# Layer 1's attention: one maximum and one reciprocal instruction for both softmax maps of a query block

## The diff under test

The eight PSUM banks become one tensor, of which the banks are views. In layer 1 the maximum instruction reads both score maps of a unit, in two neighbouring banks, and writes both maxima; it waits for both score matmuls. Both exponentials then wait for this one instruction. The two reciprocals become one over two columns of the statistics. Layer 0, with one map, issues the same instructions in number and size.

```diff
-        bank = [nc.alloc_psum_tensor(f"bank{b}", [P, NB], f32) for b in range(8)]
+        banks = nc.alloc_psum_tensor("banks", [P, 8, NB], f32)
+        bank = [banks[:, b, :] for b in range(8)]
...
                         for m in range(maps):
-                            act.wait_ge(S["negmax"], maps * u + m + 1)
+                            act.wait_ge(S["negmax"], u + 1)
...
-                            for m in range(maps):
-                                dve.wait_ge(S["score_full"], maps * u + m + 1)
-                                b = bank[(2 * u + m) % 4] if maps == 2 else bank[u % 4]
-                                nc.vector.tensor_reduce(stat[:, m, u:u + 1], b[:, 0:nk], AX, ALU.max,
-                                                        negate=True).then_inc(S["negmax"], 1)
+                            dve.wait_ge(S["score_full"], maps * (u + 1))
+                            b0 = 2 * u % 4 if maps == 2 else u % 4
+                            nc.vector.tensor_reduce(stat[:, 0:maps, u], banks[:, b0:b0 + maps, 0:nk], AX, ALU.max,
+                                                    negate=True).then_inc(S["negmax"], 1)
...
-                        for m in range(maps):
-                            ins = nc.vector.reciprocal(stat[:, 4 + m, w:w + 1], stat[:, 2 + m, w:w + 1])
-                        link(ins)
+                        link(nc.vector.reciprocal(stat[:, 4:4 + maps, w], stat[:, 2:2 + maps, w]))
```

## The program it belongs to

```python
def attend(q1, q2, k, v):
    s1 = jnp.einsum("bhqd,bhld->bhql", q1, k[0]).astype(jnp.float32) * scale
    s2 = jnp.einsum("bhqd,bhld->bhql", q2, k[1]).astype(jnp.float32) * scale
    p = _softmax32(s1) - lam * _softmax32(s2)
    return jnp.einsum("bhql,bhle->bhqe", p.astype(v.dtype), v)

def finish(o):
    return _merge_heads(rms_norm(o, subln) * (1.0 - lam_init)) @ w_o
```

## Baseline

| what | value |
|---|---|
| time, median of three runs | 2795.26 us |
| time of the profiled execution | 2795.81 us |
| its span | 2794.0 us |
| TensorE busy, of the span | 2551.6 us (91%) |
| VectorE busy, of the span | 1745.5 us (62%) |
| stretch 915.8 to 1008.3 us (layer 1's attention) | 92.5 us |
| in it, TensorE, VectorE, ScalarE busy | 76.97, 77.41, 64.09 us |
| in it, mean granted TensorE clock | 0.87 of full |

### Its profile

The page is one execution under the profiler, slowest core; times in us unless marked ns, Lnnn a source line. Parts: engine busy times, 40 slices in busy tenths (PEclk is TensorE's granted clock), DMA queues, the critical chain, the costliest instruction groups (busy, mean ns, idle before and its releaser), DMA issues.

```text
span 2794.0 us, 37371 instructions
## 1 busy us (share of the span) xinstructions
PE 2551.6 (91%) x14154; PEld 2071.7 (74%) x14154; DVE 1745.5 (62%) x2438; ACT 1354.7 (48%) x2390; POOL 466.0 (17%) x443
## 2 busy tenths in 40 slices
PE   5988899999999889999999986788999999777997
PEld 3754787777789468777788875567777788755997
DVE  5665677774444767777534368867777534456875
ACT  5566455553342656555425345536555424255663
POOL 0000221110100013111102056623111101101111
PEclk9989999999999899999999998889999999898998
DMA  6610446653232013565433210013565434512563
GB/s 227 189 46 8 140 132 180 181 172 106 78 99 89 10 38 91 174 180 173 136 98 92 79 51 1 1 38 91 175 180 173 136 98 95 129 34 61 167 177 117
DMA packets 451409, 310.38 MB, mean 111 GB/s; under 512 B 24144, under 2 KB 401024, under 8 KB 451232
## 3 DMA queue, kind: packets, MB, share of 16 engines
q1 hardware_dynamic: 448896, 307.39, 37.9%
q10 hardware_dynamic: 2336, 0.61, 0.1%
HBM read 306.91 MB, written 1.05 MB: 110 GB/s over the span
## 4 chain that ended last, share of the span: by engine, by line
PE 78%; DVE 9%; ACT 6%; issue 4%; DMA 2%; SPq 1%; POOL 0%; ACTq 0%; DVEq 0%; POOLq 0%
PE bank L1458 64%; PE bank L1508 5%; PE bank L1635 2%; PE bank L1676 2%; PE bank L1648 1%; DVE slab_lo L865 1%; DMA slab_raw<-in_mod_w 1%; ACT slab_hi L426 1%; DMA slab_raw<-in_d_w_qkv 1%; ACT p L612 1%; DVE stat L1091 1%; DVE scores L1204 1%; DVE masked L1198 1%; ACT pt L624 1%; ACT hb L441 1%
## 5 line engine op out<-in xcount | busy, mean ns | idle before, releaser
L865 DVE TENSOR_TENSOR slab_lo<-slab_raw,slab_hi 128x1024 fp32r<-128x1024 f32 (+1 forms) x580 | 752.5, 1314 | 413.1 <-ACT slab_hi L426 411.5
L1458 PE MATMUL bank<-h_hi,slab_hi 128*128 128x512 f32 (+1 forms) x2416 | 845.3, 350 | 44.8 <-DVE slab_lo L865 28.9
L1458 PE MATMUL bank<-h_lo,slab_hi 128*128 128x512 f32 (+1 forms) x2416 | 836.5, 346 | 0.0
L1458 PE MATMUL bank<-h_hi,slab_lo 128*128 128x512 f32 (+1 forms) x2416 | 835.5, 346 | 0.0
L426 ACT ACTIVATE slab_hi<-slab_raw 128x1024 fp32r<-128x1024 f32 (+1 forms) x580 | 591.1, 1039 | 338.6 <-PE bank L1458 294.9
L1458 PEld LDWEIGHTS bank<-h_hi,slab_hi 128*128 128x128 f32 x2416 | 465.1, 193 | 116.5 <-issue 47.8
L1458 PEld LDWEIGHTS bank<-h_lo,slab_hi 128*128 128x128 f32 x2416 | 465.4, 193 | 54.8 <-issue 0.8
L1458 PEld LDWEIGHTS bank<-h_hi,slab_lo 128*128 128x128 f32 x2416 | 465.0, 192 | 54.9
L832 ACT ACTIVATE conv<-bank,prm 128x512 f32<-128x512 f32 (+1 forms) x176 | 127.5, 725 | 433.6 <-PE bank L1458 433.6
L1449 POOL TENSOR_TENSOR g<-conv,conv 128x512 f32<-128x512 f32 (+1 forms) x88 | 148.0, 1682 | 827.6 <-DVE conv L1332 690.7
L1458 PE MATMUL bank<-g_hi,slab_hi 128*128 128x512 f32 (+1 forms) x770 | 269.0, 349 | 2.1 <-ACT res_t L477 2.1
(11 more groups left out here) (214 smaller groups left out, 3317.0 us busy)
## 6 DMA issues: line engine op xcount, KB each, us to landing
slab_raw<-in_mod_w SPq DMA_DIRECT2D x192, 512.0 KB, 3.8
slab_raw<-in_ffn_w_up SPq DMA_DIRECT2D x176, 512.0 KB, 4.4
slab_raw<-in_ffn_w_down SPq DMA_DIRECT2D x64, 512.0 KB, 3.8
slab_raw<-in_ffn_w_down SPq DMA_DIRECT2D x32, 384.0 KB, 3.4
slab_raw<-in_b_w_qkv SPq DMA_DIRECT2D x24, 512.0 KB, 3.7
slab_raw<-in_c_w_in SPq DMA_DIRECT2D x24, 512.0 KB, 3.8
slab_raw<-in_d_w_qkv SPq DMA_DIRECT2D x24, 512.0 KB, 7.4
slab_raw<-in_a_w_qkv SPq DMA_DIRECT2D x12, 512.0 KB, 5.0
```

Source lines behind the costliest of these rows:

```text
L865: nc.vector.tensor_tensor(wlo[slot][:, 0:w], raw[slot][:, 0:w], whi[slot][:, 0:w].bitcast(f32), ALU.subtract).then_inc(s_lo, 1)
L1458: ins = mm(out, l, r, start=first and n == 0, stop=last and n == 2)
```

## Measured

The edit hardly moved the run time (+0.26%).

The changed kernel takes 2799.89 us (median of 21 runs, 2797.11 to 2808.90); the kernel before took 2793.42 us (median of 21 runs, 2790.10 to 2798.83). The ratio is 1.0026, with a 95% interval of 1.0019 to 1.0033: slower by 7.3 us, 5.3 to 9.2 us (the means stand 7.24 us apart, the medians 6.47 us). The profiled execution of the changed kernel took 2808.90 us, the longest of its 21, so its span stands 13.1 us above that of before, and not all of that is the change.

A forecast was written before the change was run, and what follows sets the result against it. Layer 1's attention was taken as bound by a ring through VectorE, ScalarE and TensorE. Six heads' 4.8 us plus about 1 us for the first two made 5.8 us of loss: 2801.0 us, range 2796.5 to 2805.

The forecast's parts named there:

- VectorE's share of busy time would not decide; its waits would: Layer 1's attention: VectorE is busy 77 of 92.5 us yet waits, so latency there counts as much as its work.
- The saving was forecast at 0.13 us per unit: VectorE, merged maximum and shared reciprocal: about 0.13 us saved in each of 32 units, 4.2 us in all.
- The fourth iteration puts 0.53 us on the path: A head's fourth iteration: ScalarE's root follows the delayed exponentials, VectorE idles for it, and 0.53 us goes onto the path.
- The first iteration adds 0.27 us: A head's first iteration: ScalarE's later copy releases the transposes, then VectorE's next scores; adds about 0.27 us.
- The second and third iterations give back little: A head's second and third iterations: little returned, since TensorE has the scores ready only as VectorE comes for them.
- 0.8 us per head, 5.8 in all: Layer 1's attention: about 0.8 us for each of six heads with a root in the loop, 5.8 us in total.
- the first two heads, forecast at about 1 us: First two heads of layer 1's attention: about 1 us of loss, beside 4.8 us for the other six.
- the clock: Granted clock, kept outside the sum: a lower one in longer waits could add a few microseconds.
- The way to a faster time, 2791 us, by absorbed delays: Layer 1's attention: unseen slack absorbs the exponentials' delay and VectorE's 4.2 us come off, giving 2791 us.

## Review

### Why the prediction was right, and which terms were off

**The main cause.** The change puts the row maxima of both score maps into one instruction. The merged maximum lets the first of a unit's two exponentials start 1.32 us after the maxima begin instead of 0.79, and ScalarE, which works in order, brings everything behind it later. Making only the first exponential wait for both maxima, with no instruction merged, gave a ratio of 1.0025 (1.0013 to 1.0037); the change gave 1.0026 (1.0019 to 1.0033). So the loss is this wait; the merged instructions as such show no cost, within the intervals.

**VectorE's share of busy time would not decide; its waits would.** Right in kind, and the saving came out a little smaller than forecast. VectorE saved 0.4 to 0.5 us of work per head, and each head grew by over 0.8 us. The saving was forecast at 0.13 us per unit from the lengths of the rows: a merged maximum at 1.22 and 0.68 us (1225 and 686 ns measured). In five heads VectorE's busy time fell from 50.94 to 48.76 us, 0.11 us per unit.

**The fourth iteration puts 0.53 us on the path.** Right in place and size. VectorE's idle time ahead of the output's normalisation, where it waits for ScalarE's root for the output's scale, went from 0.98 to 1.64 us: 0.53 of delay and the 0.13 that VectorE saved. With the merged maximum in the fourth unit of each head alone, a full-clock head went from 11.48 to 12.02 us. With the root put ahead of the exponentials, the shared instructions cost 0.27 us per head instead of 0.94, and no longer show in the total (ratio 0.9970 with them, 0.9976 without, both to the kernel before). So most of the loss arises where VectorE waits for this root.

**The first iteration adds 0.27 us,** as ScalarE's copy, the transposes and the scores come later. Right: with the merged maximum in the first unit alone a full-clock head took 11.75 us, 0.27 more. **The second and third iterations give back little.** They gave back nothing, and the sum of the parts falls short: 11.48 plus 0.54 plus 0.27 is 12.29, and the full-clock head of the changed kernel took 12.42. Sharing the reciprocals alone made such a head 0.11 us shorter (11.37), so 0.13 to 0.24 us per head come from the rest, the merged maxima of the second and third units among it. They were not taken apart.

**0.8 us per head, 5.8 in all.** A head, from one normalisation of an output to the next, grew by 0.94 us at full clock and 0.84 with a dip, which is a part of the head at 1.2 GHz. The 8.05 us by which the profiled attention grew (from the last copy of the values to the first matmul of the next projection, 102.41 to 110.46 us) are 0.80 up to the first normalisation, 5.09 in the five heads between normalisations, and 2.16 after the last of these. The forecast had about 1.8 us for the first of these, 4.0 us for the five heads (0.8 each), and nothing for the last. So the first two heads, forecast at about 1 us, cost nearly nothing, at nearly the same granted clock (0.78 before, 0.79 after): the 0.80 us hold the 0.8 forecast for the third head already. The term that was missing is the clock, which the prediction kept outside the sum, as a few microseconds that a lower clock might add. In the five heads, three ran with a dip before and four after, which is worth 0.7 us of the 5.09. The 2.16 us at the end, after the last unit's maxima, are all clock, as these two rows show, of before and of the changed kernel:

```profile
1006.84:1016.74 9.90, 5.97 (x25) 3.95 (x26) 4.23 (x9) 4.86 (x9) 0.00 (x0) 1.00 0.00 1
```

```profile
1015.05:1027.11 12.06, 8.56 (x25) 5.68 (x26) 4.18 (x8) 4.88 (x9) 0.00 (x0) 0.72 0.01 2
```

The same 25 matmuls take 9.90 us at a granted clock of 1.00 and 12.06 at 0.72. When the first exponential alone was delayed, this end ran at 1.00 and took 9.91, so it isn't the delay itself. It differs from kernel to kernel with where the dip falls, and from run to run: the four runs of the changed kernel above 2805 us, the traced one among them, have the lowest granted clocks of its 21 (0.953 and 0.954; the others 0.955 to 0.958). The other 17 have a mean of 2799.38 us, 5.7 us above the kernel before. So 1.6 us of the mean loss of 7.3 go with these four runs; how much clock is in the remaining 5.7 stays open, since only one run of each kernel has a trace.

**The number, 2801.0 us, against 2799.89.** It is closer than its terms, in part by luck. It was added onto 2795.26 us, the median of three runs, and the median of 21 is 2793.42, 1.84 us lower. The loss of 5.8 us on top was 0.7 us under the difference of the medians, 6.47 us, and 1.5 us under 7.3. The two errors partly cancel.

**The way to a faster time, 2791 us, by absorbed delays.** It didn't come. Sharing the reciprocals alone, which delays no exponential, left the time at a ratio of 0.9999 (0.9990 to 1.0007): of 1.9 us that VectorE saved, 0.37 us came off the attention, and the wait for the root grew from 0.98 to 1.04 us. VectorE's saved time has little worth while that wait stands behind it.

### What to carry to other kernels

Merging two instructions saves one fixed cost, here 0.06 us for a maximum, and makes the first consumer wait for the second half, here 0.53 us. Before merging, look at whether the consumer already idles on the producer's row: if it does and works in order, everything behind it slips, also things that have nothing to do with the pair, such as the root here. Where an engine waits in the same iteration for something small that stands behind large work on another engine, moving that small thing ahead can be worth more than the merge could save: here the root ahead of the exponentials took some 6 to 8 us off the kernel before (medians 5.79 and 8.04 us lower, ratios 0.9976 and 0.9970).

### What the runs showed of the hardware

The granted TensorE clock fell and rose again within one head. The kernel before and the changed one have a gap of 1.74 to 2.59 us ahead of the transposes in a head's first iteration, and seven of their ten heads ran partly at 1.2 GHz. In five of the seven the four score matmuls of the latent unit right behind the gap took 2.08 us, in the other two 1.63 and 1.14 us, where the lower clock fell mostly on the matmuls after them. The same matmuls take 1.13 us at full clock, as later in the same head of the kernel before:

```profile
950.47 2.08 PE L1635 MATMUL bank<-qk 64*128 64x512 f32 x4
...
954.38 1.13 PE L1635 MATMUL bank<-qk 64*128 64x512 f32 x4
```

With the root ahead of the exponentials other transposes and scores fell into that gap, and two of 0.3 us were left of it in the changed kernel:

```profile
956.86 0.41 PE L1648 MATMUL banks<-cst,p 128*128 128x128 f32 x2 [0.31 <-ACT pt L630]
...
958.21 0.63 PE L1648 MATMUL banks<-cst,p 128*128 128x128 f32 x4 [0.30 <-DVE p L1108]
```

The longest gap in such a head is then 0.70 us, elsewhere, and all ten heads of the two kernels with that edit ran at 1.00. Of the 1.3 us that the changed kernel's heads are shorter with this edit than the mean head of the kernel before (10.68 against 11.96), about 0.5 us is thus clock (11.96 less the 11.48 of a full-clock head). That the gap is the cause of the dip is not shown, as the edit moves other work too, and the dip is not certain: heads with the gap ran at 1.00 too, two of five in the kernel before and one of five in the changed one. The Trainium skill, "TensorE: Matmul & The Clock Gate", section "Part 1: The HAM clock gate", says that activity releases a throttle whose lower level is 1.2 GHz; the rows agree as far as the heads with the gap filled never showed the lower level.
